# A hybrid state-space and convolution block on eight cores: squares, outputs and weight units put in another order

## The chip, the cores and the metric

The program runs on the 8 cores of one Trainium2 chip, each core on its own 256 of the 2048 tokens. The time is that of the slowest core, in device microseconds, the median of several runs. A core has a TensorE (PE, matmul), a VectorE (DVE), a ScalarE (ACT), a GpSimd (POOL) and a SyncE (SP), which issues most of the transfers. Cores 0 to 3 are on one die, 4 to 7 on the other. Engines run their own lists of instructions in order and wait for each other by semaphores.

## The reference

One layer, all in float32, with D_MODEL 1024, SEQ 2048 and D_FF 2816:

```python
mod = jax.nn.silu(c) @ w_ada + b_ada
sh1, sc1, gt1, sh2, sc2, gt2 = jnp.split(mod, N_MOD, axis=-1)
h = modulate(rms_norm(x, g_norm_mix), sh1, sc1)
z_in = h @ w_in
u, p = z_in[..., :SSM_WIDTH], z_in[..., SSM_WIDTH:]
y = jax.nn.gelu(s5_mixer(u, ...))
val, gate = jnp.split(y @ w_glu + b_glu, 2, axis=-1)
y_ssm = val * jax.nn.sigmoid(gate)
y_pool = multiscale_pool(p, w_pool, b_pool, pool_scale)
x = x + gt1 * (jnp.concatenate([y_ssm, y_pool], axis=-1) @ w_out)
h = modulate(rms_norm(x, g_norm_ffn), sh2, sc2)
v, g = jnp.split(h @ w_up, 2, axis=-1)
g = causal_dwconv(g, w_conv, b_conv)
x = x + gt2 * ((jax.nn.silu(g) * v) @ w_down)
```

A final RMSNorm follows. The state-space part needs the inputs of all earlier tokens, so each core computes `u` for the whole sequence up to its end, and the rest for its own tokens alone.

## The kernel before

Products are made of pairs of values: each float32 operand is split into a high half (rounded by ACT, `x_h`, `w_h`, `hid_h`) and a low half (the rest, by a subtraction on DVE, `x_l`, `w_l`, `hid_l`), and three matmuls (high by high, high by low, low by high) make one product.

**Front.** Sixteen tiles of 128 tokens are projected to `u`, one after the other (`u_tile`). For each, SP loads `x_raw`, ACT makes its high half (`x_high`, L473) and its squares in two halves (`squares`, L480), DVE its low half (`x_low`, L939). PE does 8 pairs of matmuls with the high half, then 8 with the low half; behind the third pair it sums the squares (`sum_rows`, L1404), for which it waits. ACT copies the sums out (`rows_out`), and for a window of tiles (0 to 3, 4 to 7, ...) DVE starts the reciprocal root (`window_start`), ACT takes the square root (`window_root`, L502, its first use loads a table), and DVE ends it (`window_end`, L887 to L891). Only then can DVE copy a tile's result out of its bank (`u_out`, L965). Banks are reused: from tile 6 on, PE waits for the output of an earlier tile (`u_ev`).

In between PE makes the norm of the core's own rows (`own_norm`, `own_spread`; DVE from L881), which ACT scales (`own_scaled`, L582) and splits (`own_high`, L586; DVE `own_low`, L982). Behind tile 9 PE projects these to the pool input (`pool_in`, L1351 to L1353). It waits for both own low halves, for the outputs of tiles up to 5 and for the low halves of four weight units (`unit_low`, L1030). DVE then builds the input map of the state space (`in_step`, L1038 to L1050) and the tables of powers (`powers_parts` and `powers_sum`, L1016 to L1024), which PE transposes within tiles 10 to 15 (`flip_powers`, L1516). Three buffers hold the powers, so DVE waits for PE's transposes in turn.

**Mixer (channel mixer).** All weights come as units of 128 by 1024 in a ring: four raw slots, four slots of high halves (`unit_high`, L529) and four of low ones. Unit by unit the order is `g0 v0 g1 v1 d0 g2 v2 d1 ...`: gate, value and down weights of the 22 steps. PE runs `up(j)` and then `down(j - 1)` (L1754). DVE and ACT do in step `j` what the function `ring_units` lists as `before`, `behind` and `last`: units whose halves are made at three places of the step. Of the last modulation, a tile a step is multiplied and summed on DVE in steps 3 to 10 (`mod_tile`, L1212). `first_gate` is step 0's gate, into which the last of the sums of squares for the second norm (`norm_sum`) is put.

Of the kernel before, what the change touches and what calls it, by code (L numbers as in the profile page):

```python
# [28 lines left out]
KD = D // P  # L29
# [17 lines left out]
NF = D_FF // P  # L47
# [36 lines left out]
def unit_g(j):  # L84
    return U_FF + (0 if j == 0 else 3 * j - 1)


def unit_v(j):
    return unit_g(j) + 1


def unit_d(j):
    return U_FF + (3 * j + 4 if j < NF - 1 else 3 * NF - 1)


def ring_units(j):

    before = [unit_v(j + 1)] if 0 < j < NF - 1 else []
    behind = [unit_d(j)] if j < NF - 1 else []
    last = [unit_g(j + 2)] if j < NF - 2 else [unit_d(NF - 1)] if j == NF - 2 else []  # L100
    return before, behind, last


# [19 lines left out]
def build(nc, I):  # L123
# [140 lines left out]
    ring_hi, ring_lo = sem("ring_hi"), sem("ring_lo")  # L264
# [203 lines left out]
    def _(act):  # L468
        def x_high(n):
            act.wait_ge(ld_x[n % 2], 16 * (n // 2 + 1))  # L470
            if n >= 2:
                act.wait_ge(u_mm, n - 1)
            A.copy(xh[n % 2][:], xraw[n % 2][:]).then_inc(x_hi, 1)  # L473

        def squares(n):

            for h in range(2):
                if n:
                    act.wait_ge(sq_mm, 2 * n + h - 1)
                A.activation(sq_x[h][:], xraw[n % 2][:, KD // 2 * h:KD // 2 * (h + 1)], ACT.Square).then_inc(sq_hi, 1)  # L480
# [15 lines left out]
        def window_root(i):  # L496
            c = slice(*WINDOW[i])
            half_root(stat[:, 3, c], stat[:, 2, c], ROOT_OF[i])
# [26 lines left out]
        def unit_high(u):  # L525
            act.wait_ge(ld_raw[u % NR], 16 * (u // NR + 1))
            if u >= NH:
                act.wait_ge(*used(u - NH))
            A.copy(wh[u % NH][:], raw[u % NR][:]).then_inc(ring_hi, 1)  # L529
# [49 lines left out]
        def own_scaled(ks):  # L579
            act.wait_ge(own_raw, 1)  # L580
            for k in ks:
                A.activation(own_f[:, k], own_f[:, k], ACT.Identity, scale=a1[:, k:k + 1], bias=b1[:, k:k + 1]).then_inc(own_full, 1)  # L582

        def own_high(i):
            act.wait_ge(own_full, 4 * i + 4)
            A.copy(hph[:, 4 * i:4 * i + 4], own_f[:, 4 * i:4 * i + 4]).then_inc(hp_hi, 1)  # L586
# [20 lines left out]
        for n in range(2, NTILE):  # L607
            if n not in (5, 9):
                x_high(n)
            if n == 5:  # L610
                window_root(0)
            if n == 7:
                half_root(orow[3][:], orow[2][:], OWN_ROOT)
            if n == 9:
                squares(n)
                window_root(1)
            if n == 13:
                window_root(2)
            if n == 15:
                window_root(3)  # L620
            if n != 9:
                squares(n)
            if n == 4:
                part_rows(0)
            if n == 5:
                bias_out()
            if n == 6:
                own_rows()
            if n == 10:
                for m in range(4):  # L630
                    pool_out(m)
            if n == 8:
                own_scaled(range(4))
                own_high(0)
            for r in ROUNDS.get(n - 1, ()):
                e_copy(r)
            rows_out(n)
            if n == 4:
                part_columns(0)
                x_high(5)  # L640
                bias_row()
                power_tables()
                weight_tables()
            if n == 5:
                own_squares()
            if n == 7:
                unit_high(0)
                unit_high(1)
            if n == 8:
                x_high(9)  # L650
                own_scaled(range(4, KD))
                own_high(1)
                unit_high(2)
                unit_high(3)
        last_sums()
# [79 lines left out]
        for j in range(NF):  # L735
            before, behind, last = ring_units(j)
            t, g, v = ties[j % 2], ps[j % 2], ps[2 + j % 2]
            act.wait_ge(up_g, j + 1)
            A.activation(t[:, 0:1], g[:, MT:MT + 1], ACT.Identity, scale=conv_sum[:, j:j + 1], bias=col("conv", 3 * NF + j))
            for i in range(HALO):  # L740
                last_tie = A.mul(t[:, 2 + i:3 + i], g[:, MT:MT + 1], halo_off[:, i:i + 1])
            last_tie.then_inc(tie_r, 1)
            for u in before:
                unit_high(u)
            act.wait_ge(conv_r, j + 1)
            if j >= 2:
                act.wait_ge(hid_f, j - 1)
            A.activation(sg[j % 2][:], cv[j % 2][:], ACT.Silu).then_inc(silu_r, 1)  # L748
            act.wait_ge(up_v, j + 1)
            A.copy(t[:, 1:2], v[:, OWN:OWN + 1]).then_inc(tie_r, 1)  # L750
            act.wait_ge(hid_f, j + 1)
            if j >= 2:
                act.wait_ge(down_mm, j - 1)
            A.copy(ah[j % 2][:], hf[j % 2][:]).then_inc(hid_hi, 1)  # L754
            for u in behind + last:
                unit_high(u)
        load_table(ACT.Sqrt, 2)
        for k in range(KD):
# [92 lines left out]
    def _(dve):  # L851
# [85 lines left out]
        def x_low(n):  # L937
            dve.wait_ge(x_hi, n + 1)
            TT(xl[n % 2][:], xraw[n % 2][:], xh[n % 2][:].bitcast(F32), ALU.subtract).then_inc(x_lo, 1)  # L939
# [12 lines left out]
        def window_start(first, end):  # L952
            c = slice(first, end)
            dve.wait_ge(sq_ev, end + 1)
            rstd_start(sum_row[end % 2][:, P + first:P + end], stat[:, 1, c], stat[:, 2, c], 32)

        def window_end(first, end, n):
            c = slice(first, end)
            rstd_end(stat[:, 3, c], stat[:, 1, c], stat[:, 4, c], n)
# [66 lines left out]
        def unit_low(u):  # L1026
            dve.wait_ge(ring_hi, u + 1)
            if u >= NH:
                dve.wait_ge(*used(u - NH))
            TT(wl[u % NH][:], raw[u % NR][:], wh[u % NH][:].bitcast(F32), ALU.subtract).then_inc(ring_lo, 1)  # L1030
# [94 lines left out]
        unit_low(1)  # L1125
        own_low(0)
        x_low(9)
        unit_low(2)
        own_low(1)
        unit_low(3)  # L1130
        window_start(4, 8)
        dve.wait_ge(tab_ready, 2)
        dve.wait_ge(ld_b, 32)
        in_step(0)
        in_step(1)
        window_end(4, 8, 3)
        u_out(4)
        u_out(5)
        u_out(6)
        u_out(7)  # L1140
        for i in range(2, 5):
# [160 lines left out]
        for j in range(NF):  # L1302
            c, g, v = cv[j % 2][:], ps[j % 2], ps[2 + j % 2]
            a, t = ga[j % 2], ties[j % 2]
            before, behind, last = ring_units(j)

            dve.wait_ge(up_g, j + 1)
            if j >= 2:
                dve.wait_ge(silu_r, j - 1)
            dve.wait_ge(tie_r, 2 * j + 1)  # L1310
            L(TT(a[:], g[:, 0:MT], norm, ALU.mult))
            L(TT(a[:, 0:HALO], a[:, 0:HALO], t[:, 2:2 + HALO], ALU.add))
            L(TS(c, a[:, 0:OWN], col("conv", j), t[:, 0:1], ALU.mult, ALU.add))
            L(STT(c, a[:, 1:1 + OWN], col("conv", NF + j), c, ALU.mult, ALU.add))
            STT(c, a[:, 2:2 + OWN], col("conv", 2 * NF + j), c, ALU.mult, ALU.add).then_inc(conv_r, 1)  # L1315
            for u in before:
                unit_low(u)
            if 3 <= j < 3 + KD:
                mod_tile(3 * KD + j - 3)
            dve.wait_ge(up_v, j + 1)  # L1320
            dve.wait_ge(tie_r, 2 * j + 2)
            L(TT(va[j % 2][:], v[:, 0:OWN], norm[:, HALO:], ALU.mult))
            dve.wait_ge(silu_r, j + 1)
            if j >= 2:
                dve.wait_ge(hid_lo, j - 1)
            STT(hf[j % 2][:], va[j % 2][:], t[:, 1:2], sg[j % 2][:], ALU.add, ALU.mult).then_inc(hid_f, 1)  # L1326
            dve.wait_ge(hid_hi, j + 1)
            TT(al[j % 2][:], hf[j % 2][:], ah[j % 2][:].bitcast(F32), ALU.subtract).then_inc(hid_lo, 1)
            for u in behind + last:
                unit_low(u)  # L1330
        mod_out(3)

        for k in range(KD):
# [14 lines left out]
    def _(pe):  # L1348
# [319 lines left out]
        for t in range(KS):  # L1668
            u = U_GLU + t
# [65 lines left out]
        def first_gate():  # L1735

            pe.wait_ge(*lo_of(unit_g(0)))
            pe.wait_ge(h_lo, KD)
            for k in range(KD - 1):
                up_part(0, 0, k)  # L1740
                if k == 2:
                    norm_sum(KD - 1)
            pe.wait_ge(h_lo, KD + 1)
            up_part(0, 0, KD - 1).then_inc(up_g, 1)
# [106 lines left out]
```

## Time and profile before

| | us |
|---|---|
| median of 3 runs (lowest, highest) | 529.01 (528.58, 530.9) |
| the profiled execution | 532.14 |
| its span on the slowest core, core 3 | 530.6 |
| its spans on the 8 cores | 521.6 to 530.6 |
| busy on core 3: PE, DVE, ACT, POOL | 478.6, 372.5, 233.4, 42.7 |

The time counts the whole execution, the span runs from the first to the last instruction of a core. An engine's busy time says little alone: what matters is which engine the others wait for in each stretch. A row of a timeline gives the start, the length, the engine, the line, the operation with its output and inputs, and in brackets how long the engine had been idle and whose end released it.

### The profile page before, as it was taken

How to read it: one execution, taken by the hardware profiler on the slowest of the kernel's cores; microseconds unless marked ns; L12 is line 12 of the kernel's file. 1: busy time of each engine (PE TensorE's matmuls, PEld its weight loads, DVE VectorE, ACT ScalarE, POOL GpSimd, SP SyncE). 2: the span in 40 equal slices, each digit the busy share in tenths (PEclk: the TensorE clock that was granted, in tenths of full speed). 3: DMA queues.
4: the chain of work that ended last, by engine and by line, in shares of the span. 5: the costliest groups of instructions: out<-in, count | busy, mean ns of one | idle time of the engine just before them, and what ended most of it. 6: DMA issues, size and time to landing. Idle time of an engine off the chain costs nothing.

```text
span 530.6 us, 10581 instructions; the slowest of 8 cores (521.6 to 530.6 us)
## 1 busy us (share of the span) xinstructions
PE 478.6 (90%) x3510; PEld 414.6 (78%) x3510; DVE 372.5 (70%) x782; ACT 233.4 (44%) x453; POOL 42.7 (8%) x80
## 2 busy tenths in 40 slices
PE   3599979869997897898979997999999999999993
PEld 0266647659866795487767997999999999999993
DVE  4887347798599798356164577778878777777763
ACT  1362284811553505136244555445344454545353
POOL 2000000000000195435000000000000000000000
PEclk9989999979899999798879999888888989898985
DMA  7997432310420556369996233675765556454402
GB/s 216 335 309 259 133 104 60 116 42 22 115 63 2 133 148 201 103 165 325 337 338 230 98 112 119 223 254 166 271 200 202 181 174 202 166 183 146 142 1 81
DMA packets 28870, 88.52 MB, mean 167 GB/s; under 512 B 6864, under 2 KB 8016, under 8 KB 28304
## 3 DMA queue, kind: packets, MB, share of 16 engines
q1 hardware_dynamic: 26160, 86.72, 51.0%
q10 hardware_dynamic: 2656, 1.12, 0.8%
q8 instruction: 29, 0.48, 0.4%
q14 instruction: 25, 0.20, 0.2%
HBM read 83.50 MB, written 1.05 MB: 159 GB/s over the span
## 4 chain that ended last, share of the span: by engine, by line
PE 71%; DVE 11%; issue 6%; DMA 5%; ACT 4%; SPq 1%; DVEq 1%; ACTq 0%
PE bank L1754 13%; PE bank L1351 11%; PE bank L1353 10%; PE bank L1352 10%; PE bank L1457 4%; PE bank L1458 4%; DMA w_raw<-units 3%; PE bank L1464 3%; PE bank L1553 3%; PE bank L1404 1%; PE bank L1361 1%; PE bank L1582 1%; PE bank L1586 1%; ACT w_h L529 1%; PE bank L1516 1%
## 5 line engine op out<-in xcount | busy, mean ns | idle before, releaser
L1030 DVE TENSOR_TENSOR w_l<-w_raw,w_h 128x1024 fp32r<-128x1024 f32 x82 | 98.9, 1226 | 33.1 <-ACT w_h L529 33.0
L1351 PE MATMUL bank<-h_h,w_h 128*128 128x260 f32 (+1 forms) x352 | 104.7, 297 | 0.3 <-DVE h_l L1278 0.3
L1353 PE MATMUL bank<-h_h,w_l 128*128 128x260 f32 (+1 forms) x352 | 104.5, 297 | 0.0
L1352 PE MATMUL bank<-h_l,w_h 128*128 128x260 f32 (+1 forms) x352 | 104.3, 296 | 0.0
L529 ACT CAST w_h<-w_raw 128x1024 fp32r<-128x1024 f32 x82 | 83.6, 1046 | 27.1 <-PE bank L1353 16.2
L1351 PEld LDWEIGHTS bank<-h_h,w_h 128*128 128x128 f32 x352 | 73.5, 209 | 0.7 <-issue 0.6
L1352 PEld LDWEIGHTS bank<-h_l,w_h 128*128 128x128 f32 x352 | 73.5, 209 | 0.0
L1353 PEld LDWEIGHTS bank<-h_h,w_l 128*128 128x128 f32 x352 | 73.5, 209 | 0.0
L1754 PE MATMUL bank<-hid_h,w_h 128*128 128x256 f32 x176 | 52.8, 300 | 2.9 <-DVE w_l L1030 2.9
L1457 PE MATMUL bank<-wu_h,x_h 128*128 128x512 f32 x120 | 52.6, 438 | 0.2
L1754 PE MATMUL bank<-hid_l,w_h 128*128 128x256 f32 x176 | 52.6, 299 | 0.0
L1754 PE MATMUL bank<-hid_h,w_l 128*128 128x256 f32 x176 | 52.5, 298 | 0.0
L1458 PE MATMUL bank<-wu_l,x_h 128*128 128x512 f32 x120 | 47.9, 399 | 0.0
L1754 PEld LDWEIGHTS bank<-hid_h,w_h 128*128 128x128 f32 x176 | 37.4, 212 | 3.2 <-issue 3.0
L1754 PEld LDWEIGHTS bank<-hid_h,w_l 128*128 128x128 f32 x176 | 37.4, 213 | 0.0
L1754 PEld LDWEIGHTS bank<-hid_l,w_h 128*128 128x128 f32 x176 | 37.4, 213 | 0.0
L748 ACT ACTIVATE silu<-conv 128x256 f32<-128x256 f32 x22 | 9.2, 418 | 51.3 <-DVE conv L1315 51.3
L1464 PE MATMUL bank<-wu_h,x_l 128*128 128x512 f32 x120 | 31.7, 400 | 0.0
L1457 PEld LDWEIGHTS bank<-wu_h,x_h 128*128 128x128 f32 x120 | 23.1, 192 | 9.4 <-issue 6.2
L754 ACT CAST hid_h<-hid_f 128x256 fp32r<-128x256 f32 x22 | 8.9, 407 | 47.2 <-DVE hid_f L1326 47.2
L1464 PEld LDWEIGHTS bank<-wu_h,x_l 128*128 128x128 f32 x120 | 22.3, 191 | 5.2 <-issue 0.8
L939 DVE TENSOR_TENSOR x_l<-x_raw,x_h 128x1024 fp32r<-128x1024 f32 x16 | 19.6, 1222 | 9.0 <-ACT x_h L473 8.3
(324 smaller groups left out, 935.3 us busy)
## 6 DMA issues: line engine op xcount, KB each, us to landing
w_raw<-units SPq DMA_DIRECT2D x82, 512.0 KB, 4.3
mod_raw<-w_adr SPq DMA_DIRECT2D x24, 512.0 KB, 11.3
ada<-w_adr SPq DMA_DIRECT2D x16, 512.0 KB, 11.3
x_raw<-xu SPq DMA_DIRECT2D x16, 512.0 KB, 4.5
mod_raw<-w_ada SPq DMA_DIRECT2D x8, 512.0 KB, 4.8
x_own<-xo SPq DMA_DIRECT2D x2, 1120.0 KB, 12.5
wu_raw<-wu SPq DMA_DIRECT2D x4, 512.0 KB, 17.1
it_swapped<-it SPq DMA_DIRECT2D x4, 512.0 KB, 7.2
```

Source lines behind the costliest of these rows:

```text
L529: A.copy(wh[u % NH][:], raw[u % NR][:]).then_inc(ring_hi, 1)
L748: A.activation(sg[j % 2][:], cv[j % 2][:], ACT.Silu).then_inc(silu_r, 1)
L939: TT(xl[n % 2][:], xraw[n % 2][:], xh[n % 2][:].bitcast(F32), ALU.subtract).then_inc(x_lo, 1)
L1030: TT(wl[u % NH][:], raw[u % NR][:], wh[u % NH][:].bitcast(F32), ALU.subtract).then_inc(ring_lo, 1)
L1351: T.matmul(out, sh, mh, start=first, stop=False)
L1352: T.matmul(out, sh, ml, start=False, stop=False)
L1353: return T.matmul(out, sl, mh, start=False, stop=last)
L1457: T.matmul(o, xh[n % 2][:, k], wuh[:, k], start=k == 0, stop=False)
L1458: T.matmul(o, xh[n % 2][:, k], wul[:, k], start=False, stop=False)
L1464: last = T.matmul(o, xl[n % 2][:, k], wuh[:, k], start=False, stop=k == KD - 1)
L1553: last = T.matmul(ps[r % 4][:, g % 4 * P:(g % 4 + 1) * P], ee[:, h, g, :], us[:, h, g, :], start=h == 0, stop=h == 1)
L1754: last = T.matmul(o, s[u % NH][:, ks], m[j % 2][:], start=j == 0 and k % 2 == 0 and n == 0, stop=j == NF - 1 and n == 2, skip_group_check= ...
```

## The change

The order of instructions changes at these places, on all engines; no instruction is added or dropped.

- ACT: the squares of tile 5 go ahead of the root of the first window. Those of tile 9 follow its high half, ahead of the second group of own rows, and the root of the second window comes behind the own rows' second high half, ahead of units 2 and 3.
- DVE: the statistics of tiles 4 to 7 and the outputs of tiles 4 and 5 go ahead of the low halves of unit 2, of the second own rows and of unit 3. The input map waits for `ring_lo` at 4.
- Mixer: the down unit's halves (`behind`) are made ahead of the hidden row's high half on ACT and ahead of its low half on DVE. The modulation tile goes to the end of the step. The last down unit is made in the last step.
- PE: the last sum of squares is put behind the first of `first_gate`'s products instead of the third.

```diff
 def ring_units(j):
-    before = [unit_v(j + 1)] if 0 < j < NF - 1 else []
+    before = [unit_v(j + 1)] if 0 < j < NF - 1 else [unit_d(NF - 1)] if j == NF - 1 else []
     behind = [unit_d(j)] if j < NF - 1 else []
-    last = [unit_g(j + 2)] if j < NF - 2 else [unit_d(NF - 1)] if j == NF - 2 else []
+    last = [unit_g(j + 2)] if j < NF - 2 else []
...
-            if n == 5:
-                window_root(0)
             if n == 7:
                 half_root(orow[3][:], orow[2][:], OWN_ROOT)
-            if n == 9:
-                squares(n)
-                window_root(1)
...
             if n != 9:
                 squares(n)
+            if n == 5:
+                window_root(0)
...
             if n == 8:
                 x_high(9)
+                squares(9)
                 own_scaled(range(4, KD))
                 own_high(1)
+                window_root(1)
                 unit_high(2)
                 unit_high(3)
...
             A.copy(t[:, 1:2], v[:, OWN:OWN + 1]).then_inc(tie_r, 1)
+            for u in behind:
+                unit_high(u)
             act.wait_ge(hid_f, j + 1)
...
-            for u in behind + last:
+            for u in last:
                 unit_high(u)
...
         x_low(9)
+        window_start(4, 8)
+        window_end(4, 8, 3)
+        u_out(4)
+        u_out(5)
         unit_low(2)
         own_low(1)
         unit_low(3)
-        window_start(4, 8)
         dve.wait_ge(tab_ready, 2)
         dve.wait_ge(ld_b, 32)
+        dve.wait_ge(ring_lo, 4)
         in_step(0)
         in_step(1)
-        window_end(4, 8, 3)
-        u_out(4)
-        u_out(5)
         u_out(6)
         u_out(7)
...
-            if 3 <= j < 3 + KD:
-                mod_tile(3 * KD + j - 3)
             dve.wait_ge(up_v, j + 1)
...
             STT(hf[j % 2][:], va[j % 2][:], t[:, 1:2], sg[j % 2][:], ALU.add, ALU.mult).then_inc(hid_f, 1)
+            for u in behind:
+                unit_low(u)
             dve.wait_ge(hid_hi, j + 1)
             TT(al[j % 2][:], hf[j % 2][:], ah[j % 2][:].bitcast(F32), ALU.subtract).then_inc(hid_lo, 1)
-            for u in behind + last:
+            for u in last:
                 unit_low(u)
+            if 3 <= j < 3 + KD:
+                mod_tile(3 * KD + j - 3)
...
                 up_part(0, 0, k)
-                if k == 2:
+                if k == 0:
                     norm_sum(KD - 1)
```

## Rows read from the trace of the kernel before

**Rows 1.** The list of cores: span and mean granted TensorE clock.

```profile
core 3: 530.6 us, clock 0.897
core 4: 526.4 us, clock 0.953
```

**Rows 2.** Busy time by stretch, core 3, the mixer: busy (instructions), PEclk, DMA.

```profile
326.00:412.00 86.00, 86.00 (x654) 86.00 (x653) 68.57 (x115) 38.79 (x83) 0.00 (x0) 0.83 0.63 217
412.00:515.00 103.00, 103.00 (x800) 102.83 (x800) 75.43 (x127) 48.77 (x103) 0.00 (x0) 0.87 0.46 152
```

**Rows 3.** Busy time by stretch, core 4, the same two stretches.

```profile
326.00:412.00 86.00, 80.73 (x659) 79.46 (x657) 68.74 (x115) 38.12 (x81) 0.00 (x0) 0.99 0.63 217
412.00:515.00 103.00, 99.07 (x812) 98.53 (x811) 75.69 (x130) 52.61 (x113) 0.00 (x0) 0.98 0.44 146
```

**Rows 4.** Timeline of PE, core 4: first matmul of down projections 1, 10, 20.

```profile
329.01 0.28 PE L1754 MATMUL bank<-hid_h,w_h 128*128 128x256 f32 x1
...
415.04 0.36 PE L1754 MATMUL bank<-hid_h,w_h 128*128 128x256 f32 x1 [0.84 <-DVE w_l L1030]
...
501.50 0.28 PE L1754 MATMUL bank<-hid_h,w_h 128*128 128x256 f32 x1
```

**Rows 5.** Timeline of DVE, core 5, one of steps 3 to 10.

```profile
348.58 1.22 DVE L1212 SCALAR_TENSOR_TENSOR mod_raw<-mod_raw,c_silu 128x1024 f32<-128x1024 f32 x1
...
351.52 0.43 DVE L1328 TENSOR_TENSOR hid_l<-hid_f,hid_h 128x256 fp32r<-128x256 f32 x1 [0.65 <-ACT hid_h L754]
352.54 2.36 DVE L1030 TENSOR_TENSOR w_l<-w_raw,w_h 128x1024 fp32r<-128x1024 f32 x2 [0.59 <-ACT w_h L529]
```

**Rows 6.** Timeline of PE, core 3, 74 to 136 us.

```profile
74.03 0.83 PE L1404 MATMUL bank<-sq_x,ones 128*32 128x128 f32 x16 [3.02 <-ACT sq_x L480]
...
79.48 0.47 PE L1457 MATMUL bank<-wu_h,x_h 128*128 128x512 f32 x1
...
104.59 0.84 PE L1404 MATMUL bank<-sq_x,ones 128*32 128x128 f32 x16 [2.26 <-ACT sq_x L480]
...
114.53 0.57 PE L1351 MATMUL bank<-hp_h,w_h 128*128 128x280 f32 x1 [4.21 <-DVE u L965]
...
135.05 0.70 PE L1516 MATMUL bank<-ident,t_buf 128*128 128x128 f32 x4
```

**Rows 7.** Busy time by stretch, core 3, behind the third stall.

```profile
116.00:120.00 4.00, 4.00 (x19) 4.00 (x18) 4.00 (x8) 0.00 (x0) 0.00 (x0) 0.50 0.01 4
```

**Rows 8.** Timeline of ACT, core 3, 71 to 102 us.

```profile
71.75 1.28 ACT L502 ACT_TABLE_LOAD   x1
...
73.16 1.13 ACT L480 ACTIVATE sq_x<-x_raw 128x512 f32<-128x512 f32 x2
...
97.59 1.05 ACT L473 CAST x_h<-x_raw 128x1024 fp32r<-128x1024 f32 x1
98.55 2.16 ACT L582 ACTIVATE own_f<-own_f,b,a 128x280 f32<-128x280 f32 x4
100.79 1.13 ACT L586 CAST hp_h<-own_f 128x1120 fp32r<-128x1120 f32 x1
```

**Rows 9.** Timeline of DVE, core 3, 78 to 145 us.

```profile
78.58 2.73 DVE L965 SCALAR_TENSOR_TENSOR u<-bank,stat,u_bias 128x512 f32<-128x512 f32 x4 [0.25 <-DVE tbase L1005]
...
85.12 0.45 DVE L881 TENSOR_SCALAR own_row<-bank 128x280 f32<-128x280 f32 x1 [2.69 <-PE bank L1493]
...
106.92 0.69 DVE L1038 TENSOR_TENSOR it<-b_in,x 128x512 f32<-128x512 f32 x1
...
129.22 0.62 DVE L1024 TENSOR_TENSOR t_buf<-t_buf,t_tmp 128x448 f32<-128x448 f32 x1
...
144.36 0.62 DVE L1016 TENSOR_TENSOR t_buf<-tbase,lc 128x448 f32<-128x448 f32 x1 [1.02 <-PE bank L1516]
```

**Rows 10.** Timeline of PE, core 3: the first down projection.

```profile
323.25 0.36 PE L1754 MATMUL bank<-hid_h,w_h 128*128 128x256 f32 x1 [2.86 <-DVE w_l L1030]
```

**Rows 11.** Timeline of DVE, core 3, step 0 of the mixer.

```profile
319.67 0.48 DVE L1326 SCALAR_TENSOR_TENSOR hid_f<-value_n,ties,silu 128x256 f32<-128x256 f32 x1 [0.17 <-DVE value_n L1322]
...
321.77 2.36 DVE L1030 TENSOR_TENSOR w_l<-w_raw,w_h 128x1024 fp32r<-128x1024 f32 x2 [0.59 <-ACT w_h L529]
```

## The prediction

> **What bounds the kernel now.** I read the list of cores first, then busy time by stretch, then the chain of waits, and then the order of single instructions around each place that the diff touches. The list of cores [rows 1] shows a span of 530.6 us on core 3 at a mean granted clock of 0.897, and 526.4 us on core 4 at 0.953. The profiled execution took 532.14 us, so 1.5 us lie around its slowest span; the median of the runs shown is 529.01, which is 3.1 below that execution and 1.1 above what core 4 alone would give (526.4 + 1.5 = 527.9). That gap decides how the two kinds of core are weighed below.
>
> The channel mixer, from about 320 us to 515 us, is a chain of 22 steps of 72 matmuls. On core 3 [rows 2] PE is busy for all of both stretches, and 654 matmuls in 86 us are 9.47 us a step at a clock of 0.83, 800 in 103 us are 9.27 at 0.87. On core 4 [rows 3] the clock is 0.99 and 0.98, but in the first stretch PE is busy 80.7 of 86 us. So the same steps are bound by PE's clock on core 3, and by something else on core 4. The starts of core 4's down projections [rows 4] show it: from step 1 to step 10 they are (415.04 - 329.01) / 9 = 9.56 us apart, from step 10 to step 20 (501.50 - 415.04) / 10 = 8.65 us, and the first ends with PE waiting for a low half of a weight from DVE. Steps 3 to 10 are those with a modulation tile on DVE. An undisturbed core (core 5) shows DVE's step there [rows 5]: a tile of 1.22, then 0.65 us idle for the high half of the hidden row from ACT, then 0.59 us idle for the high half of the next weight from ACT. Both are waits for the other engine, not work.
>
> In the front (40 to 185 us) PE stalls three times on core 3 [rows 6]: 3.02 us for the squares of tile 5, 2.26 us for those of tile 9, and 4.21 us before the pool projection, for DVE's output of tile 5. After the last stall the granted clock is 0.50 for a while [rows 7], which is the 1.2 GHz level.
>
> **The change, tiles 5 to 9.** Nothing is removed but idle time; instructions change places. Squares of tile 5 now go ahead of the table load and the root. The load takes 1.28 us and the squares started 1.41 us after it [rows 8], so the squares come 1.41 us earlier, and the root comes later by the squares, 1.05 us. PE's 3.02 us falls to about 1.6. But the root feeds DVE's statistics, four table steps and the first outputs, and tile 6 reuses bank 0, so PE waits for the first output: it began at 78.58 and took 0.7 us [rows 9], and tile 6 began at 79.48 [rows 6], at once. With the root 1.05 later tile 6 begins near 80.5, and PE idles 2.5 us there instead. So this edit, which looks like a gain of 1.4, costs 1.05 us up to tile 9; the row norm in DVE moves from 85.12 [rows 9] to 86.2.
>
> Tile 9's squares follow its high half on ACT (97.59 [rows 8] + 1.05 + 0.96 = 99.6), long before PE wants them: the 2.26 us go. ACT then makes the squares (1.1), scales the own rows (2.24, from 98.55 to 100.79), makes their high half (1.13) [rows 8] and takes the root, which ends near 104.2. DVE starts the statistics earlier but waits for that root: an estimated 1.1 for the four short steps behind it, two outputs of 0.68 (a quarter of 2.73 [rows 9]), then a weight's low half (1.15, half of 2.36 [rows 5]) and the own rows' low half (1.3, by the same rate over 1120 columns instead of 1024), to 109.2. The pool projection starts at 109.3 instead of 114.53: **5.2 us earlier on PE**.
>
> DVE's own work is only reordered. From the first step of the input map (106.92) to the first sum of the powers (129.22 + 0.54) were 22.84 us [rows 9], of which 1.1 + 1.4 have moved ahead, so 20.4 are left; it starts behind one more weight, at 110.4, and ends at 130.8, 1.0 later than before. PE needs that sum for the first transpose of tile 10. PE took 135.05 - 114.53 = 20.5 us from the projection to that transpose [rows 6], with 4 to 6 us at half rate in it [rows 7], which cost 2 to 3; without them 18, so PE is there at 127 and waits near 4 us. So most of the 5.2 us is given back, and PE idles as long as it did ahead of 114.53, where its clock fell. The transpose comes at 130.9 instead of 135.05 [rows 6]. The third transpose then freed DVE's buffer for the work at 144.36 [rows 9], 9.3 us behind; at that pace it comes at 140.2, and a clock at half for 4 to 6 us costs PE 2 to 3 more, about half of it hidden by DVE's own steps: 141.3, **3.0 us**. From there DVE ran almost without a wait to 180 us, so this is what reaches the end of the front. Bounds: if the clock does not fall and PE waits for nothing, DVE's steps of 0.6 and 1.2 alone take 8 us, so 5.5; if tile 5 or 6 falls to half rate too, tile 6 and the row norm come 2 to 3 us later and nothing is left. For core 4 I take 2.5, between the bounds and nearer to core 3.
>
> The wait on ring_lo at 4 costs 0.1 at most: the subtraction it asks for ends just ahead on the same engine, and only the input map is queued behind it. The loads queued on SP behind the own rows (b_in) start 2 us later, but their use is 3.4 later too. Stages from 185 to 310 us start from the end of the front and move as a whole, transfers too, as each of them is issued behind a semaphore of it.
>
> **The change, first norm and first step.** The last sum of squares moves ahead by six matmuls of 0.13 us [rows 2], 0.8 us; DVE's last low half before it hides some, I take 0.5 (0 to 0.8). PE then waits 2.86 us before the first down projection [rows 10]. There, DVE finished the hidden row, waited for ACT's high half, made the low half, waited again and made the weight's low half; its hidden row began at 319.67 [rows 11]. Now ACT makes the weight's high half ahead of the hidden row, and DVE the low half right behind it (319.2 + 0.45 + 1.15), then the hidden low half (0.42): 321.3 against 323.25, **1.9 us** (1.0 to 2.6).
>
> **The change, steps 3 to 10.** The two idle times of 0.65 and 0.59 us are filled, as the low half of the down weight now stands between, and ACT's high half of the gate weight has the time of it. DVE's step falls from 9.56 to 9.56 - 1.24 = 8.3 us, under PE's 8.65, so PE sets it. Nine steps save 86.0 - 9 x 8.65 = **8.2 us on core 4**, and nothing on core 3, where PE's clock sets 9.47. The modulation tile moved to the end stands ahead of nothing that PE needs within a step; SP's next load of a value weight waits 1.2 us longer for its use, and has a whole step left beside a landing of 4.3 (this is the cover; without it each step would cost about 1 us). The last down weight moves into the last step, 1.15 on DVE, beside an idle of ACT: 0 to 1.2, I take 0.4.
>
> **Sum.** Core 4: 2.5 + 1.9 + 8.2 - 0.4 = 12.2, to 514.2. Core 3: 3.0 + 1.9 - 0.4 = 4.5, to 526.1. Which core is the slowest depends on whether a die runs at core 3's clock in the mixer. The median of the runs lies nearer to core 4, so I take executions without that: 529.0 - 12.2 = 516.8.
>
> **Rivals.** First, a die is held at core 3's clock: the gain is 4.5, and on the scale of the median 524.5. For it speaks the profile itself [rows 2]; against it that the three timed runs were all faster than the profiled one.
> Second, DVE stays the bound in the mixer, as a hidden row or a weight waits in a way that I miss: half of the 8.2 is left and half of the front's 2.5, so 522. The sum of 8.3 against 8.65 leaves only 0.35 us.
> Third, on the other side: the denser stream lowers the granted clock on the other die as well. At core 3's 9.47 us a step core 4's mixer would take 20 x 9.47 = 189.4 instead of 181.2, 8.2 longer, against 4.0 from the other edits: 4.2 slower, 533.2. It decides from 9.26 us a step, a clock of about 0.93. Against it core 4 ran its last ten steps with PE busy throughout at 0.98 to 1.00 [rows 3].
> The Trainium skill (TensorE: Matmul & The Clock Gate, Seeing it yourself) tells of a peak-current limit that takes a whole die to 13/16 of its clock while its cores are loaded with matmuls. Core 3's 0.83 agrees with it, core 4's 0.98 does not; by that rule this third case would hold, with 533.2.
> Fourth, the front gives nothing and the mixer only its first step: 527, no change that can be told.
>
> **How the numbers follow.** Chances: 0.52 for the forecast (514 to 520), 0.20 for a die at core 3's clock (523 to 527), 0.14 for DVE as the bound (519 to 524), 0.07 for the denser stream (530 to 535), 0.07 for nothing. A difference under 0.5% (2.6 us) can't be told from none. Faster takes the forecast, DVE as the bound, and 0.16 of the case of the held die: 0.82; same takes the rest of that, the case of nothing and the milder end of the denser stream: 0.12; slower 0.06. The range reaches from the forecast's lower end to the second case's middle, 513.5 to 526.
>
> **What would show it.** PE's idle before tile 6 near 2.5 us; none at the squares of tile 9; the pool projection 5 us earlier; 4 to 5 us of idle at the first transpose of tile 10 with DVE's sum as what ends it; under 1.5 us before the first down projection; steps of 8.65 us on an undisturbed core with PE busy throughout. Steps over 9.2 us with a clock near 0.8 on all cores would make me wrong, or idle of DVE behind ACT left in steps 3 to 10.

## The result and the profile after

The changed kernel takes 512.5 us (512.4 to 512.8), the kernel before 529.4 beside it: a ratio of 0.9678, with a 95% interval of 0.9655 to 0.9702, or 16.9 us less. The forecast was 516.8 in a range of 513.5 to 526. The sign, and the edit that carries the gain, came out as predicted; the size did not. The gain is 4.7 us larger than forecast and the time lies 1 us below the range. One of nine executions of the changed kernel took 525.3 us, with the mean granted clock of cores 0 to 3 at 0.89 to 0.95 and of the others at 0.96 to 0.97; the ratios leave out such executions, of every kernel.

The list of cores of the profiled execution after, which answers to [rows 1]:

```profile
core 3: 511.3 us, clock 0.960
core 4: 509.6 us, clock 0.959
```

The mixer by stretch (length, PE busy with its count, PEld, DVE, ACT, POOL, granted clock, DMA share, GB/s), core 3 and then core 4, against [rows 2, 3]:

```profile
326.00:412.00 86.00, 86.00 (x721) 86.00 (x721) 76.06 (x128) 44.82 (x94) 0.00 (x0) 1.00 0.74 242
```

```profile
326.00:412.00 86.00, 86.00 (x722) 86.00 (x721) 76.08 (x129) 44.25 (x91) 0.00 (x0) 1.00 0.76 239
```

Both cores now issue 72 matmuls in about 86 / 722 x 72 = 8.6 us, PE has no idle time, and the granted clock is 1.00, the 2.4 GHz level. The starts of core 4's down projections 0, 1, 10, 20 and 21, which answer to [rows 4]:

```profile
316.29 0.35 PE L1758 MATMUL bank<-hid_h,w_h 128*128 128x256 f32 x1 [0.70 <-DVE hid_l L1330]
...
324.96 0.28 PE L1758 MATMUL bank<-hid_h,w_h 128*128 128x256 f32 x1
...
402.42 0.28 PE L1758 MATMUL bank<-hid_h,w_h 128*128 128x256 f32 x1
...
488.49 0.28 PE L1758 MATMUL bank<-hid_h,w_h 128*128 128x256 f32 x1
...
492.45 0.36 PE L1758 MATMUL bank<-hid_h,w_h 128*128 128x256 f32 x1 [0.93 <-DVE hid_l L1330]
```

From 1 to 10 they are (402.42 - 324.96) / 9 = 8.61 us apart, from 10 to 20 also 8.61. The step that DVE held at 9.56 us is PE's. The first wait is 0.70 instead of the 2.86 of [rows 10]. DVE in one of these steps, core 5, against [rows 5]:

```profile
359.27 0.42 DVE L1313 TENSOR_TENSOR gate_n<-bank,row 128x258 f32<-128x258 f32 x1
...
363.77 1.22 DVE L1031 TENSOR_TENSOR w_l<-w_raw,w_h 128x1024 fp32r<-128x1024 f32 x1
364.90 0.42 DVE L1330 TENSOR_TENSOR hid_l<-hid_f,hid_h 128x256 fp32r<-128x256 f32 x1
365.52 1.23 DVE L1031 TENSOR_TENSOR w_l<-w_raw,w_h 128x1024 fp32r<-128x1024 f32 x1 [0.20 <-ACT w_h L529]
366.67 1.22 DVE L1214 SCALAR_TENSOR_TENSOR mod_raw<-mod_raw,c_silu 128x1024 f32<-128x1024 f32 x1
...
367.81 0.42 DVE L1313 TENSOR_TENSOR gate_n<-bank,row 128x258 f32<-128x258 f32 x1
```

The wait of 0.65 for ACT's hidden half is gone, that of 0.59 for the weight's half is 0.20, and gate to gate is 8.54 us.

What the forecast did not look at is the end of the mixer. These are rows of **before** that did not stand ahead of the prediction: PE on core 4, the last matmul of down projection 20 and the first two of 21.

```profile
504.26 0.28 PE L1754 MATMUL bank<-hid_h,w_l 128*128 128x256 f32 x1
507.52 0.55 PE L1754 MATMUL bank<-hid_h,w_h 128*128 128x256 f32 x1 [2.99 <-DVE hid_l L1328]
507.88 0.41 PE L1754 MATMUL bank<-hid_l,w_h 128*128 128x256 f32 x1
```

And DVE on core 4 in step 21, the last, up to the low half of the hidden row that PE waits for:

```profile
499.78 2.36 DVE L1030 TENSOR_TENSOR w_l<-w_raw,w_h 128x1024 fp32r<-128x1024 f32 x2 [0.70 <-ACT w_h L529]
502.06 0.42 DVE L1311 TENSOR_TENSOR gate_n<-bank,row 128x258 f32<-128x258 f32 x1
...
506.96 0.42 DVE L1328 TENSOR_TENSOR hid_l<-hid_f,hid_h 128x256 fp32r<-128x256 f32 x1 [0.65 <-ACT hid_h L754]
```

DVE starts this step's gate at 502.06, 0.56 us behind the start of projection 20 (501.50), when PE has already finished both the gate and the value of the step. The stretch from 508 us on core 4, by busy time and clock:

```profile
508.00:510.00 2.00, 2.00 (x11) 2.00 (x10) 0.75 (x2) 0.52 (x3) 0.00 (x0) 0.50 0.03 8
```

PE waits 2.99 us for the last hidden row (2.97 to 3.02 on cores 4 to 7; 0 to 0.64 on cores 0 to 3, where PE ran at the lower clock of [rows 2]), and then the clock is at its lower level, 1.2 GHz, for the better part of the last projection. From the start of projection 20 to the last matmul of 21, at 511.62, are 10.1 us. After, DVE starts the last gate at 486.64, 1.85 us ahead of projection 20; the wait is 0.93 us, the clock stays:

```profile
492.00:494.00 2.00, 1.55 (x13) 1.58 (x14) 0.87 (x4) 1.28 (x2) 0.00 (x0) 1.00 0.00 0
```

and the last matmul starts at 495.28, 6.8 us behind 488.49. That is 3.3 us: 2.06 of them are the shorter wait, 1.27 the clock.

The front on core 3, PE (the first matmul behind each wait), against [rows 6]:

```profile
72.04 0.84 PE L1408 MATMUL bank<-sq_x,ones 128*32 128x128 f32 x16 [1.64 <-ACT sq_x L480]
80.05 0.47 PE L1461 MATMUL bank<-wu_h,x_h 128*128 128x512 f32 x1 [2.60 <-DVE u L966]
...
110.58 0.37 PE L1355 MATMUL bank<-hp_h,w_h 128*128 128x280 f32 x1 [0.45 <-DVE hp_l L983]
...
132.18 0.65 PE L1520 MATMUL bank<-ident,t_buf 128*128 128x128 f32 x4 [4.32 <-DVE t_buf L1025]
```

and the clock by stretch there, first that of [rows 7], then the one behind the first transpose:

```profile
116.00:120.00 4.00, 4.00 (x33) 4.00 (x33) 4.00 (x7) 0.39 (x1) 0.00 (x0) 1.00 0.00 0
...
132.00:136.00 4.00, 3.82 (x12) 3.05 (x13) 4.00 (x8) 0.84 (x2) 0.00 (x0) 0.58 0.00 0
```

The waits and the low clock moved from the pool projection to the first transpose, as the prediction had it.

### The profile page after: what moved, and what is told of

The parts are those of the page before. It is cut to its first block, busy times and chain, and to the rows that moved or that the text cites. A ratio compares the mean times of both kernels' runs of the same rounds, so it can differ in the third digit from the quotient of the medians.

```text
span 511.3 us, 10582 instructions; the slowest of 8 cores (505.5 to 511.3 us)
## 1 busy us (share of the span) xinstructions
PE 459.8 (90%) x3510; PEld 394.3 (77%) x3510; DVE 370.2 (72%) x782; ACT 235.2 (46%) x453; POOL 42.2 (8%) x80
## 3 DMA queue, kind: packets, MB, share of 16 engines
HBM read 83.50 MB, written 1.05 MB: 165 GB/s over the span
## 4 chain that ended last, share of the span: by engine, by line
PE 64%; DVE 18%; issue 7%; ACT 5%; DMA 4%; DVEq 1%; SPq 0%; ACTq 0%
PE bank L1758 12%; PE bank L1355 9%; PE bank L1357 9%; PE bank L1356 9%; PE bank L1461 4%; DMA w_raw<-units 3%; PE bank L1462 3%; PE bank L1468 3%; PE bank L1365 2%; PE bank L1557 2%; PE bank L1586 1%; PE bank L1590 1%; PE bank L1408 1%; PE bank L1520 1%; ACT w_h L529 1%
## 5 line engine op out<-in xcount | busy, mean ns | idle before, releaser
L1355 PE MATMUL bank<-h_h,w_h 128*128 128x260 f32 (+1 forms) x352 | 99.7, 283 | 0.3 <-DVE h_l L1280 0.3
L1357 PE MATMUL bank<-h_h,w_l 128*128 128x260 f32 (+1 forms) x352 | 99.5, 283 | 0.0
L529 ACT CAST w_h<-w_raw 128x1024 fp32r<-128x1024 f32 x82 | 86.1, 1052 | 28.2 <-PE bank L1357 16.8
L1356 PE MATMUL bank<-h_l,w_h 128*128 128x260 f32 (+1 forms) x352 | 98.8, 281 | 0.0
L1355 PEld LDWEIGHTS bank<-h_h,w_h 128*128 128x128 f32 x352 | 66.3, 188 | 0.7 <-issue 0.6
L1356 PEld LDWEIGHTS bank<-h_l,w_h 128*128 128x128 f32 x352 | 66.3, 188 | 0.0
L1357 PEld LDWEIGHTS bank<-h_h,w_l 128*128 128x128 f32 x352 | 66.1, 188 | 0.0
L1758 PEld LDWEIGHTS bank<-hid_h,w_h 128*128 128x128 f32 x176 | 33.7, 192 | 2.0 <-issue 2.0
L1758 PEld LDWEIGHTS bank<-hid_h,w_l 128*128 128x128 f32 x176 | 33.7, 191 | 0.0
L1758 PEld LDWEIGHTS bank<-hid_l,w_h 128*128 128x128 f32 x176 | 33.7, 191 | 0.0
L1462 PEld LDWEIGHTS bank<-wu_l,x_h 128*128 128x128 f32 x120 | 22.8, 190 | 3.5 <-issue 0.2
```

Source lines behind the costliest of these rows:

```text
L1355: T.matmul(out, sh, mh, start=first, stop=False)
L1356: T.matmul(out, sh, ml, start=False, stop=False)
L1357: return T.matmul(out, sl, mh, start=False, stop=last)
L1462: T.matmul(o, xh[n % 2][:, k], wul[:, k], start=False, stop=False)
L1758: last = T.matmul(o, s[u % NH][:, ks], m[j % 2][:], start=j == 0 and k % 2 == 0 and n == 0, stop=j == NF - 1 and n == 2, skip_group_check= ...
```

## The experiments

All kernels side by side. The ratio is to runs of the kernel before beside them (530.6 us for the first four experiments, 529.4 for the next, 531.3 for the last), and counts more than the time. The four columns behind it are means over the eight cores, worked out from first and last starts in the profiled execution: start of the pool projection, start of the first state matmul (the end of the front), from the first gate projection to the first down projection, and from the first to the last start of a matmul `bank<-hid_h,w_h` of the down projections, which is the mixer.

| kernel | time, us | ratio [95%] | pool | state | to down | mixer |
|---|---|---|---|---|---|---|
| before | 529.4 | 1 | 115.8 | 182.8 | 15.0 | 192.2 |
| after | 512.5 | 0.9678 [0.9655, 0.9702] | 110.5 | 181.5 | 13.0 | 178.7 |
| mixer's edits alone | 514.4 | 0.9696 [0.9667, 0.9724] | 115.8 | 182.4 | 13.0 | 178.7 |
| front's edits alone | 529.6 | 0.9983 [0.9962, 1.0003] | 110.8 | 181.9 | 15.0 | 191.2 |
| halves alone | 515.2 | 0.9723 [0.9687, 0.9758] | 116.4 | 183.0 | 13.6 | 178.4 |
| tile last alone | 530.7 | 1.0007 [0.9986, 1.0027] | 116.4 | 182.8 | 15.0 | 191.5 |
| after again | 512.3 | 0.9672 [0.9658, 0.9686] | 109.5 | 180.5 | 12.9 | 178.8 |
| last weight back | 512.9 | 0.9687 [0.9669, 0.9705] | 110.0 | 180.9 | 13.0 | 178.4 |
| powers early | 509.3 | 0.9621 [0.9600, 0.9641] | 110.2 | 178.2 | 13.0 | 178.4 |
| extra subtraction | 514.2 | 0.9708 [0.9693, 0.9723] | 110.5 | 181.7 | 13.0 | 178.8 |
| late steps old | 514.4 | 0.9682 [0.9653, 0.9710] | 110.7 | 181.7 | 12.9 | 178.8 |
| early steps old | 522.6 | 0.9840 [0.9802, 0.9878] | 110.3 | 181.4 | 14.4 | 186.3 |
| root first | 513.2 | 0.9674 [0.9643, 0.9704] | 110.2 | 181.7 | 12.9 | 178.8 |
| powers early, root first | 509.8 | 0.9605 [0.9579, 0.9630] | 109.8 | 177.8 | 12.9 | 178.4 |

The mean of 192.2 of before holds cores 2 and 3, with a clock of 0.83 in the first stretch of the mixer (194.7 and 193.5 us), and cores 0 and 1, with 0.86 (191.7 and 191.8); cores 4 to 7 have 191.0 to 191.9. In the other profiled executions the clock there is 1.00 on every core. In kernels that are alike up to there, the front's end still differs by 1 us between executions (181.5 and 180.5 for the changed kernel), so differences of 1 to 2 us in time are read with care and the columns are the sharper measure.

**The mixer alone, and the front alone.** The first kernel is before with every hunk of the diff from the mixer, the second with every hunk from the front.

> The kernel before with the mixer's edits alone (halves of the down weight ahead of the hidden row's halves, the last down weight in the last step, the modulation tile at the end of a step, the norm sum earlier); the front is as before. Theory A (the mixer gives what the forecast missed; read on core 4 as 9.0 us in steps 0 to 20, 3.4 in the last step, 2.1 between the first gate and the first down projection): 14 to 15 us faster than before, about 514.5. Theory B (the front gives the missing 4.7 us, because the pool projection's 5 to 6 us are not given back): the mixer gives the forecast's 9.7, about 519.5. Theory C (the missing time is granted clock on the die that was low, and comes only with the denser stream in both stages): 4 to 8 us faster, with cores at a clock near 0.83 in the mixer.

> The kernel before with the front's edits alone (squares of tiles 5 and 9 earlier, outputs of tiles 4 and 5 ahead of the input map). Theory A: the pool projection starts 4 to 6 us earlier, PE waits near 4 us at the first transpose, and the first gate projection is only 1 to 2 us earlier: 527.5 to 528.5, within 0.5% of before. Theory B: 5 to 7 us faster, about 523. The forecast's own term was 2.5 to 3.0.

0.9696 and 0.9983, or 16.1 and 0.9 us; the two add up to the change. The mixer gives what the forecast missed. The front brings the pool projection 5 us forward and the state matmuls 1 us: theory B falls. In theory C's case cores of the first kernel would have run at 0.83; all had 178.7 us in the mixer. In the kernel with the front's edits alone PE waits 2.81 to 2.84 us at the last down projection on all eight cores, so that wait belongs to the old order of the mixer and not to one die.

**Which edit of the mixer.** The third kernel takes only this from the diff (on ACT and DVE alike):

```
+            for u in behind:
+                unit_low(u)
             dve.wait_ge(hid_hi, j + 1)
             ...
-            for u in behind + last:
+            for u in last:
                 unit_low(u)
```

and the fourth only the move of `mod_tile` to the end of the step.

> The kernel before with one edit: the high and low half of a step's down weight stand ahead of the hidden row's halves; the modulation tile, the last down weight and the norm sum stay where they were. Theory A (DVE's two waits for ACT in a step, 0.65 and 0.59 us, were what held steps 1 to 10 at 9.56 us, and DVE reached the last gate late behind two weights): steps of 8.6 us, 12 to 13.5 us faster than before, about 516.5. Rival D (the modulation tile ahead of the value's step was what held the steps): steps stay above 9.2 us, 3 to 6 us faster.

> The kernel before with one edit: the modulation tile at the end of a step instead of ahead of the value's step. Theory A: DVE has the same work and the same two waits in a step, so steps 3 to 10 stay near 9.56 us: within 1 us of before, 528 to 530. Rival D: 8 us faster, about 521.

The halves alone have a mixer of 178.4, 0.3 shorter than the whole change; their first and last wait on core 4 are

```profile
318.67 0.36 PE L1758 MATMUL bank<-hid_h,w_h 128*128 128x256 f32 x1 [1.41 <-DVE hid_l L1332]
...
494.51 0.36 PE L1758 MATMUL bank<-hid_h,w_h 128*128 128x256 f32 x1 [0.60 <-DVE hid_l L1332]
```

That is 13.1 us less in the mixer than the kernel with the tile moved, and 1.4 less ahead of it; the ratio, which is to before, says 14.7. The tile's place gives nothing. Rival D falls. So the waits of DVE for ACT were the bound. The mixer of the whole change is 0.3 longer; the next group shows that this is the last down weight's move, which the prediction had at 0.4.

**The changed kernel again, and three edits of it.** The last weight goes back by the lines of `ring_units`. The kernel with early powers has the last weight back too, and its powers come early by this in the loop of 16 rounds (with the memset of the third buffer behind it; the hunk is cut):

```
-        for i in range(5, CH):
-            in_step(i)
...
+            if r == 1:
+                powers_sum(1, parts)
+                in_step(6)
+                in_step(7)
...
+            if r == 0:
+                in_step(5)
```

and the extra subtraction is one line:

```
             dve.wait_ge(hid_hi, j + 1)
+            if 3 <= j < 3 + KD:
+                TT(va[j % 2][:], hf[j % 2][:], ah[j % 2][:].bitcast(F32), ALU.subtract)
```

> The changed kernel once more, as the measure for the three runs beside it: a ratio to before of 0.966 to 0.970, 512 to 513.5 us.

> The changed kernel with the last down weight back in the step before the last. Theory A (the gain at the end, 3.4 us on core 4, comes from DVE reaching the last gate early, and the moved weight itself costs its place in the last step): DVE idles 2.5 us ahead of the last gate, so the weight's 1.15 us are hidden there, and the last hidden row comes 0.5 to 1.0 us earlier than in the changed kernel: 0.3 to 1 us faster than it, near 512. The rival (the last weight's move is itself what gave the 3.4 us, as it stood ahead of the last gate): 1 to 3.4 us slower than the changed kernel.

> The changed kernel with the last down weight back (as in the run beside it), and in the front the last three steps of the input map (some 6 us of DVE) behind the first two sums of the powers instead of ahead of them. Theory A (the 5 to 6 us by which the pool projection comes earlier are given back in the 4.3 us wait at the first transpose, and in the stretch at a lower clock behind it): PE's wait there falls under 1.5 us, the wait goes on in part at the third transpose; the state matmuls start 1 to 3 us earlier, and the kernel is 1 to 3 us faster than the run beside it. The rival (DVE's total work from 100 to 180 us sets the end of the front, whatever PE waits for): the state matmuls start within 0.5 us, and so does the kernel.

> The changed kernel with one more subtraction of 128x256 on DVE (into a tile that is free, 0.34 us in the row of DVE's work) in each of steps 3 to 10. The forecast's sum (a DVE step of 8.3 us under PE's 8.65, 0.35 us to spare): no change, within 0.5 us of the changed kernel. The reading of the trace after (DVE's step is 8.54 us there, 0.07 to spare): steps of 8.85 to 8.9 us, 1 to 2.3 us slower than the changed kernel, with PE idle ahead of down projections.

Last weight back: the mixer is 0.3 us shorter, the time not to be told from the changed kernel's. Its move is not what gave the 3.3 us.

Powers early: 509.3 us, 3.0 less than the changed kernel beside it; 0.3 of that is the last weight. PE on core 3 at the first four transposes:

```profile
126.57 0.63 PE L1526 MATMUL bank<-ident,t_buf 128*128 128x128 f32 x4
128.88 0.60 PE L1526 MATMUL bank<-ident,t_buf 128*128 128x128 f32 x4
135.57 0.63 PE L1526 MATMUL bank<-ident,t_buf 128*128 128x128 f32 x4 [1.37 <-DVE t_buf L1025]
137.88 0.60 PE L1526 MATMUL bank<-ident,t_buf 128*128 128x128 f32 x4
```

The wait of 4.32 is gone, 1.37 is left at the third, and the state matmuls start 2.3 to 3.4 us earlier than in the executions of the changed kernel (2.7 than with the last weight back alone). So a good half of the front's 5 us had been spent in that wait and the low clock behind it.

Extra subtraction: both readings miss. The mixer is as long as without it. DVE on core 5:

```profile
355.28 0.42 DVE L1313 TENSOR_TENSOR gate_n<-bank,row 128x258 f32<-128x258 f32 x1
...
360.92 0.42 DVE L1331 TENSOR_TENSOR value_n<-hid_f,hid_h 128x256 f32<-128x256 f32 x1
361.25 0.42 DVE L1332 TENSOR_TENSOR hid_l<-hid_f,hid_h 128x256 fp32r<-128x256 f32 x1
361.59 1.22 DVE L1031 TENSOR_TENSOR w_l<-w_raw,w_h 128x1024 fp32r<-128x1024 f32 x1
...
363.87 0.42 DVE L1313 TENSOR_TENSOR gate_n<-bank,row 128x258 f32<-128x258 f32 x1
```

A step went from 8.54 to 8.59 us. In the changed kernel 0.62 us pass from the start of `hid_l` to that of the next weight's low half (364.90 to 365.52), the wait for ACT among them; here 0.67 us hold both subtractions (360.92 to 361.59), and the wait is gone. So the extra work went into the wait. The time is 2.0 us higher all the same, with intervals that do not meet, and nothing in the mixer shows it; the pool projection and the state matmuls are 1.0 and 1.2 us later than in the execution beside it, in code that is the same, but no later than in the first execution of the changed kernel, which took 512.8. The slowest core of both profiled executions, core 2, ends 2.5 us later here and started its state matmuls 3.0 us later already (183.0 against 180.0), ahead of the instruction that was added. Why the front ended later in that execution stays open.

**Where the wait at the end came from.** In before, the gate of each step started 0.5 to 0.8 us behind the start of the previous step's down projection, in steps 1 to 21 (core 4, worked out from the starts); after, it is 1.9 us ahead from step 12 on. Two kernels put the old order back in one half of the mixer, by `ring_units`, the first of them with the last down weight in the step before the last too (its lines are cut here):

```
-    behind = [unit_d(j)] if j < NF - 1 else []
+    behind = [unit_d(j)] if j < 11 else []
+    last = [unit_d(j)] if 11 <= j < NF - 1 else []
...
```

and the other way round, with the last down weight where the change has it. A third and a fourth have `window_root(0)` ahead of `squares(5)` again, in the changed kernel and in the one with early powers.

> The changed kernel with the order of before in steps 11 to 21 alone (halves of the down weight behind the hidden row's halves, the last down weight in the step before the last). Debt theory (in before DVE runs 0.5 to 0.8 us behind the start of each down projection from step 1 to step 20, and never pays it back; that debt, and not the order of the last steps, is the wait of 3.0 us at the last down projection): DVE enters step 11 some 1.5 us ahead, stays ahead, PE waits under 1 us at the last down projection, and the time is within 1 us of the changed kernel, 511.5 to 513.5. Order theory (two low halves stand ahead of the last gate): PE waits about 3 us there, its clock falls to half, 3 us slower than the changed kernel, 515 to 516.

> The changed kernel with the order of before in steps 0 to 10 alone; steps 11 to 21 keep the new one. Debt theory: steps 2 to 10 of about 9.6 us and a first wait of 2.5 to 3 us before the first down projection, but with the new order DVE gets ahead in steps 11 to 20, so the last down projection waits under 1 us as in the changed kernel: 10 to 11.5 us slower than it, 522 to 524. If the debt can't be paid back: 3 us more, 525 to 527.

> The changed kernel with the root of tiles 0 to 3 ahead of the squares of tile 5 again, as before. The forecast's step (that move shifts 1 us of idle from tile 5 to tile 6 and costs 1.05 us): PE waits 3.0 us for the squares of tile 5 and nothing at tile 6, tiles 7 to 9 and the pool projection come up to 1 us earlier, and the kernel is 0 to 1 us faster than the changed one, 511.5 to 512.5. The rival (squares first is the better order, 1.4 us of idle saved): pool projection 0.5 to 1.4 us later, 513 to 513.5.

> The kernel with the first two sums of the powers ahead of the end of the input map and the last down weight back (509.3 us), and the root of tiles 0 to 3 ahead of the squares of tile 5 too. By the forecast's step 0 to 1 us faster, about 508.8; by its rival 0.5 to 1.4 us slower, about 510.3.

Late steps old: DVE on core 4 at steps 20 and 21, with both low halves ahead of the last gate as in before, and then PE's last wait:

```profile
486.54 2.36 DVE L1032 TENSOR_TENSOR w_l<-w_raw,w_h 128x1024 fp32r<-128x1024 f32 x2 [0.70 <-ACT w_h L530]
488.82 0.42 DVE L1314 TENSOR_TENSOR gate_n<-bank,row 128x258 f32<-128x258 f32 x1
...
494.29 0.36 PE L1759 MATMUL bank<-hid_h,w_h 128*128 128x256 f32 x1 [0.89 <-DVE hid_l L1331]
```

The order of the late steps is that of before, and the wait is 0.89 us and not 2.99; the mixer is 178.8, and the ratio that of the changed kernel. The order theory falls.

Early steps old: PE on core 4, the first down projection, 7 and 10, and the last:

```profile
322.65 0.36 PE L1758 MATMUL bank<-hid_h,w_h 128*128 128x256 f32 x1 [2.14 <-DVE w_l L1031]
...
387.31 0.36 PE L1758 MATMUL bank<-hid_h,w_h 128*128 128x256 f32 x1 [0.99 <-DVE w_l L1031]
...
416.33 0.36 PE L1758 MATMUL bank<-hid_h,w_h 128*128 128x256 f32 x1 [0.88 <-DVE w_l L1031]
...
506.44 0.36 PE L1758 MATMUL bank<-hid_h,w_h 128*128 128x256 f32 x1 [0.93 <-DVE hid_l L1330]
```

The early waits are back and the mixer is 7.6 us longer, but at the end PE waits 0.93. So the 2.99 us were a debt: DVE was behind in steps 1 to 10, and the old order, too slow to catch up in steps 11 to 20, carried it to the last step, where nothing hides it. How slow can be read from the starts on core 4: in before the gate of steps 11 to 14 comes 0.80, 0.65, 0.58 and 0.50 us behind the projection's start, and 0.80 again in step 15; with the new order in these steps it goes from 0.63 behind in step 12 to 0.58 ahead in step 13 and 1.79 ahead in step 14, 1.2 us a step. With the new order in the first half no debt forms (with late steps old, DVE on core 4 then stays 1.2 to 1.75 us ahead), and in the second half it is paid back.

Root first: PE on core 3 at the squares of tile 5,

```profile
73.06 0.83 PE L1408 MATMUL bank<-sq_x,ones 128*32 128x128 f32 x16 [3.01 <-ACT sq_x L480]
```

and it does not wait at tile 6; the ratio is that of the changed kernel (0.9674 against 0.9672 and 0.9678). The same in the kernel with early powers. The move of squares ahead of the root neither gains nor costs what can be told.

## Why the prediction was right, and where it was not

Point by point on core 4, from 526.4 to 509.6, in microseconds:

| step | forecast | measured |
|---|---|---|
| front, up to the first gate projection | 2.5 | 2.0 (305.3 to 303.3; mean of all cores 1.2) |
| norm and first step | 1.9 | 2.05 (15.0 to 12.95) |
| steps 0 to 20 | 8.2 | 8.96 (320.34 to 501.50 against 316.29 to 488.49) |
| last step | -0.4 | 3.33 (10.12 to 6.79) |
| behind its last matmul's start | 0 | 0.46 (14.78 to 14.32) |
| sum | 12.2 | 16.8 |

**Steps 0 to 20: right.** DVE's two waits for ACT were the bound, the halves between them removed it, PE sets the step. DVE's step is 8.54, not 8.3, since 0.20 of a wait stayed; it was enough. The 0.8 beyond the forecast are a PE step of 8.61 instead of 8.65 and 0.4 us in steps 10 to 20, which had been counted at nothing.

**The last step: this failed.** The prediction said "Nine steps save 86.0 - 9 x 8.65 = 8.2 us on core 4" and that the last down weight "moves into the last step, 1.15 on DVE, beside an idle of ACT: 0 to 1.2, I take 0.4". Apart from that weight it counted nothing behind step 10. The 0.4 itself was right (0.3, by the mixer with and without that edit). What was missing is that DVE's lateness did not end with the modulation tiles. Projections 11 to 20 of before start 8.65 us apart, which was taken as a DVE that kept up. It only kept pace, 0.5 to 0.8 us behind, and in the last step, with no further work on PE to cover it, that became 2.99 us of idle, and a lower clock that cost 1.3 us more. Filling the waits removed this as well: 3.7 of the 4.6 us by which core 4's gain exceeds the forecast. The row of that wait stands in the trace of before.

**First norm and first step: right**, in both parts: with the norm sum early and the old order 15.0 becomes 14.4 (0.6, forecast 0.5), and the halves give 1.5 more (1.4 when they stand alone).

**The front: mechanism right, size a little high.** On core 3 the idle at tile 5 is 1.64 (forecast 1.6), at tile 6 2.60 (2.5), none at the squares of tile 9, 4.32 at the first transpose (near 4), with a clock of 0.58 in the 4 us behind it (4 to 6 us at half were forecast; it is (1 - 0.58) / 0.5 x 4 = 3.4). The pool projection comes at 110.58 instead of 109.3, since the clock is 0.68 in 80 to 84 us, behind the wait at tile 6, and the row norm comes 2.1 us later instead of 1.1; the forecast had such a fall at tile 6 as its lower bound. So the pool projection gains 4.0 on core 3, not 5.2, and the end of the front 1.3 over all cores, not 2.5 to 3.0. That core 4 shows 2.0 in the table, near the forecast, is partly luck: its state matmuls come 1.0 earlier, and the other 1.0 lies in the stretch from there to the first gate projection, which took 115.4 to 126.1 us on single cores of the profiled executions. The 1.05 us that the earlier squares were said to cost cannot be told: with the root first the pool projection starts at the same time, 110.2 against 109.5 and 110.5.

**The rivals.** A die at a lower clock came in the one execution of 525.3 us, where the forecast had 524.5 for that case, and in no profiled execution of the changed order. The denser stream as a cause of a lower clock did not show: PE was busy for all of 86 us on all eight cores at a granted clock of 1.00. The Trainium skill (TensorE: Matmul & The Clock Gate, Seeing it yourself) tells of a limit of 13/16 of the clock for a die whose cores are loaded with matmuls. These eight cores do not agree with it; cores 2 and 3 of before, at 0.83, do. What brings such a lower clock on is not shown. DVE as the bound missed by 0.07 us a step (8.54 under 8.61), closer than the forecast's 0.35.

## What to carry to other kernels

Where an engine holds up another for part of a loop, read what it does after that part as well: steps at the bound engine's pace do not show that the late one has caught up. The place to look is the last step and the fill and drain of the loop, where no further work hides the lag; add its wait to the gain, and the clock behind it if the wait is long. And work brought forward to where the next engine is not yet ready only moves the wait, as the front's 5 us show; following it to its new place gave 3 us more.

## What the runs showed of the hardware

One more subtraction of 0.34 us in each of steps 3 to 10 added 0.05 us to DVE's step, since it went into a wait for ACT: an engine that was busy 88% of a stretch (76.1 of 86 us on core 4) took it without a change of the mixer's length. And an idle of PE was followed by the lower clock in some places and not in others: behind 2.99 us at the end of before it fell to 0.50, behind 1.64 at tile 5 it stayed at 1.00 on core 3 and fell to 0.63 (76 to 80 us) on core 4, and behind 2.60 at tile 6 on core 3 it fell to 0.68 in the mean of 4 us. The stretches, core 3 twice and then core 4, all of the changed kernel:

```profile
76.00:80.00 4.00, 1.45 (x7) 0.84 (x5) 3.64 (x7) 2.42 (x4) 0.00 (x0) 1.00 0.84 286
80.00:84.00 4.00, 3.95 (x22) 1.70 (x22) 3.02 (x4) 0.39 (x1) 0.00 (x0) 0.68 0.03 10
```

```profile
76.00:80.00 4.00, 4.00 (x14) 3.21 (x13) 3.56 (x8) 4.00 (x6) 0.00 (x0) 0.63 0.82 251
```
